# Four slots for the later modulation blocks, and token tiles fetched in turns with the first modulation row

## The edit

It does five things.

- `late_w` gets four slots instead of two, the new two behind `gs`; a load waits until the unit four before it has been used. The four semaphores are the two of before and two of the token tiles'. SP issues the first four units at the end of group 0, and then in each group `f` the units of four ahead, a quarter before the weights of `f+2` and the rest behind the sums' stores.
- The units of a group (as many as before in every group) are spread over eight windows instead of four, two ahead of each of the ring's blocks; in the groups with eight units the last window stands behind the `u` sum that S4 waits for.
- The turns of the first six half vectors stay after S1 of the group that ends them; the other eight move to the group after it (14 to 21 instead of 13 to 20), and `late_acc` is used in turns there. Each turn also waits for ACT's `silu` of bank A. The last group's `late_gains` and the turn of their vectors move behind the `u` sum and the product A22.
- In the prologue SP issues two token tiles and two pieces of the first modulation row in turns; PE does the same, two `turn_in` and two `ada_mm`, then turns the row, then the context tiles, and then multiplies the second row. `raw_load(1)` goes behind the context store.
- `xc_turn` moves to a place of its own, and the wait for its store from DVE's operands to ACT in group 0, ahead of its first write there.

```diff
+LATE_UNITS = 2 * KD * (NMOD - NEARLY)
+def late_first(f):
+    n = max(0, f - LATE_FROM)
+    return min(4 * n if n < 2 * LATE_BOTH else 8 * (n - LATE_BOTH), LATE_UNITS)
+def late_turns(f):
+    last, now, after = late_first(f - 1), late_first(f), late_first(f + 1)
+    if now < after <= 8 * LATE_BOTH and after % 8 == 0:
+        return after // 8 - 1
+    return now // 8 - 1 if last < now and now > 8 * LATE_BOTH else None
...
-        late_w = [at(f"late_w{s}", ADA + 2048 * s, [P, NT]) for s in range(2)]
+        late_w = [at(f"late_w{s}", off, [P, NT]) for s, off in enumerate((ADA, ADA + 2048, GREG + 20480, GREG + 22528))]
...
-        xc_turn = at("xc_turn", ADA, [P, KD, CTX])
-        mod_row = at("mod_row", GREG, [2, NEARLY, D])
-        sq_out = at("sq_out", GREG + 8192, [P, D])
+        xc_turn = at("xc_turn", GREG, [P, KD, CTX])
+        mod_row = at("mod_row", GREG + 16384, [2, NEARLY, D])
+        sq_out = at("sq_out", piece(9), [P, D])
...
-            for k in range(KD):
-                ada_load(1, k)
+            for t in range(0, NKT, 2):
+                tile_load(t)
+                tile_load(t + 1)
+                if t < NB:
+                    ada_load(1, t)
+                    ada_load(1, t + 1)
             raw_load(0)
             for k in range(KD):
                 sp.wait_ge(ada_used, k + 1)
                 ada_load(0, k)
-            raw_load(1)
             sp.wait_ge(x_even, NKT)
             sp.wait_ge(x_odd, NKT)
             sp.dma_start(xc_scr, xc_turn[:, :, :].rearrange("p k n -> p (k n)")).then_inc(xc_out, 16)
+            raw_load(1)
...
-                if u >= 2:
-                    sp.wait_ge(late_mul, late_ops(u - 1))
+                if u >= 4:
+                    sp.wait_ge(late_mul, late_ops(u - 3))
...
+            def late_loads(f, w0, w1):
+                n = late_first(f + 1) - late_first(f)
+                for u in range(late_first(f) + 4 + w0 * n // 8, late_first(f) + 4 + w1 * n // 8):
+                    if u < LATE_UNITS:
+                        late_load(u)
             for f in range(NF):
...
-                late_loads(mine)
+                late_loads(f, 0, 2)
                 if f + 2 < NF:
                     sp.wait_ge(lo_set, BLOCKS * (f + 1))
                     raw_load(f + 2)
...
                 if f == LATE_FROM - 1:
                     sp.wait_ge(op_lo, 28)
-                    late_loads(2)
+                    for u in range(4):
+                        late_load(u)
+                late_loads(f, 2, 8)
...
-            for m in (1, 0):
-                for k in range(KD):
-                    ada_mm(m, k)
-                ada_turn(m)
+            for t in range(0, NB, 2):
+                turn_in(t)
+                turn_in(t + 1)
+                ada_mm(1, t)
+                ada_mm(1, t + 1)
+            ada_turn(1)
+            for n in range(NB, NKT + 2):
+                turn_in(n)
+            pe.wait_ge(mod_set, 1)
+            for k in range(KD):
+                ada_mm(0, k)
+            ada_turn(0)
...
-                if late_of(f):
-                    late_turn(f)
+                if late_turns(f) is not None:
+                    pe.wait_ge(silu_a, 2 * f + 2)
+                    late_turn(late_turns(f))
+
+                pe.wait_ge(lo_set, b + 7)
+                pe.wait_ge(y_out, 3 * f + 3)
+                product(f, A22, b + 6, Y, False).then_inc(used, 1)
                 if f == NF - 1:
                     pe.wait_ge(vec_set, 2)
...
+                if f == 0:
+                    act.wait_ge(xc_out, 16)
...
-            dve.wait_ge(xc_out, 16)
...
-                if k == 0 and grp > 0:
-                    dve.wait_ge(late_turned, grp)
+                if k == 0 and grp > 0:
+                    dve.wait_ge(late_turned, grp if grp <= LATE_BOTH else grp - 1)
...
                 late_window(f, 0)
+                late_window(f, 1)
                 blocks_to(b + 2 + RING_N)
-                late_window(f, 1)
+                late_window(f, 2)
+                late_window(f, 3)
                 blocks_to(b + 3 + RING_N)
-                late_window(f, 2)
+                late_window(f, 4)
+                late_window(f, 5)
                 blocks_to(b + 4 + RING_N)
-                late_window(f, 3)
+                late_window(f, 6)
+                if late_first(f) < KD * LATE_BOTH:
+                    late_window(f, 7)
                 blocks_to(b + 5 + RING_N)
...
                 blocks_to(b + 6 + RING_N)
-                late_read(f)
+                if late_first(f) >= KD * LATE_BOTH:
+                    late_window(f, 7)
+                if late_turns(f) is not None:
+                    late_read(f)
+                if f == NF - 1:
+                    late_gains()
                 blocks_to(b + 7 + RING_N)
```

More of the change, by code:

```diff
@@ L496, in _, with tile_load @@
             sp.dma_start(ident[:, :], T["ident"]).then_inc(ident_in, 16)
-            for t in range(NKT):
+            def tile_load(t):
                 src = T["x"][t * P:(t + 1) * P, :] if t < NB else T["ctx"][(t - NB) * P:(t - NB + 1) * P, :]
@@ L549, in late_load @@
                 c0 = m * D + h * NT
[L550 to L557, removed]
+                sp.dma_start(late_w[u % 4][:, :], T["w_ada"][k * P:(k + 1) * P, c0:c0 + NT]).then_inc(late_in[u % 4], 16)
+            def late_loads(f, w0, w1):
[3 more added lines that the diff above has]
+                        late_load(u)
             for f in range(NF):
-                per = late_of(f + 1)[2] // 4 if f + 1 < NF and late_of(f + 1) else 0
-                mine = late_of(f)[2] // 4 if late_of(f) else 0
                 if f > 0:
@@ L782, in late_turn @@
                         z = TURN_AT + 2 * (4 * s + d)
-                        mm = pe.matmul(ps[:, BANK_A, z:z + 2], late_acc[s][:, d * P:(d + 1) * P], ones[:, 0:2], start=False, stop=True, skip_group_check=True)
+                        acc_of = late_acc[s if grp < LATE_BOTH else grp % 2]
+                        mm = pe.matmul(ps[:, BANK_A, z:z + 2], acc_of[:, d * P:(d + 1) * P], ones[:, 0:2], start=False, stop=True, skip_group_check=True)
                 mm.then_inc(late_turned, 1)
             def turns_before(f):
-                return sum(1 for z in range(f) if late_of(z) and late_of(z)[1] + late_of(z)[2] == KD)
+                return sum(1 for z in range(f) if late_turns(z) is not None)
             for f in range(NF):
@@ L1183, in _ @@
             tile_stat(0)
-            for n in range(NKT + 2):
-                if n + 1 < NKT:
-                    tile_stat(n + 1)
+            for n in range(NB):
+                tile_stat(n + 1)
                 turned_even(n)
+            tile_stat(NKT - 1)
             def row_copy(m):
@@ L1224, in _ @@
             row_copy(1)
-            act.wait_ge(x_odd, NKT + 2)
+            for n in range(NB, NKT + 2):
+                turned_even(n)
             act.wait_ge(x_even, NKT + 2)
+            act.wait_ge(x_turned, 2 * NKT + 4)
             act.wait_ge(gain_set, 1)
@@ L1575, in _ @@
             tile_diag(0)
-            for n in range(NKT + 2):
-                if n + 1 < NKT:
-                    tile_diag(n + 1)
+            for n in range(NB):
+                tile_diag(n + 1)
                 turned_odd(n)
+            tile_diag(NKT - 1)
             def row_copy(m):
@@ L1627, in _ @@
             gain(0, ROW_G1, 1).then_inc(gain_set, 1)
+            for n in range(NB, NKT + 2):
+                turned_odd(n)
             dve.wait_ge(gain_set, 1)
@@ L1700, in late_unit @@
                     else:
-                        dve.scalar_tensor_tensor(late_acc[s][:, :], late_w[u % 2][:, :], cond[:, k, s:s + 1], late_acc[s][:, :],
+                        dve.scalar_tensor_tensor(acc_of[:, :], late_w[u % 4][:, :], cond[:, k, s:s + 1], acc_of[:, :],
                                                  ALU.mult, ALU.add).then_inc(late_mul, 1)
             def late_window(f, w):
-                if late_of(f):
-                    grp, u0, n = late_of(f)
-                    for k in range(u0 + w * n // 4, u0 + (w + 1) * n // 4):
-                        late_unit(grp, k)
+                n = late_first(f + 1) - late_first(f)
```

90 lines of the change are left out of this document (35 added, 55 removed).

## What the kernel has to compute

```python
cond_lat, cond_ctx = silu(c), silu(c_ctx)[None]
mod_lat = (cond_lat @ w_ada + b_ada).reshape(1, 9, 1024)
mod_ctx = (cond_ctx @ w_ada + b_ada).reshape(1, 9, 1024)

def macaron_ffn(x, mod, base, g, w_in, w_out):
    h = rms_norm(x, g) * (1 + mod[:, base + 1]) + mod[:, base]
    hu = h @ w_in                      # 1024 x 5632
    a, u = hu[..., :2816], hu[..., 2816:]
    return x + 0.5 * mod[:, base + 2] * ((silu(a) * u) @ w_out)

x = macaron_ffn(x, mod_lat, 0, g_ffn1, w_ffn1_in, w_ffn1_out)
ctx = macaron_ffn(ctx, mod_ctx, 0, g_ffn1, w_ffn1_in, w_ffn1_out)
# mixer with mod 3, 4, 5; second feed-forward block with mod 6, 7, 8; last norm
```

## The kernel as it stood

| what | us |
|---|---|
| three runs | 1455.63, 1467.0, 1533.47 |
| their median | 1467.0 |
| the profiled execution | 1456.5 |
| its span on the slowest core, 7 | 1454.4 |
| spans of the cores | 1438.6 to 1454.4 |
| PE, DVE, ACT busy on core 7 | 1254.7, 873.8, 566.7 |

### Profiler output for the unedited kernel

The page is one execution under the profiler, slowest core; times in us unless marked ns, Lnnn a source line. Parts: engine busy times, 40 slices in busy tenths (PEclk is TensorE's granted clock), DMA queues, the critical chain, the costliest instruction groups (busy, mean ns, idle before and its releaser), DMA issues.

```text
span 1454.4 us, 16808 instructions; the slowest of 8 cores (1438.6 to 1454.4 us)
## 1 busy us (share of the span) xinstructions
PE 1254.7 (86%) x6432; PEld 1055.4 (73%) x6432; DVE 873.8 (60%) x1270; ACT 566.7 (39%) x910; POOL 49.4 (3%) x34
## 2 busy tenths in 40 slices
PE   5859999999999877787887599999999798987897
PEld 5148787787877666666676598788888697875776
DVE  3386565655655444444452358588664956878776
ACT  6353232222322222222222254344454535667565
POOL 0000000000000000000000000012110500000000
PEclk9969999999999888888888799999999999998989
DMA  8603334323423333434325913244432452349994
GB/s 267 203 14 106 98 110 129 110 76 109 147 92 98 105 127 105 127 105 127 105 83 153 318 58 94 81 123 128 132 117 73 119 179 96 116 137 307 302 317 166
DMA packets 129811, 198.58 MB, mean 137 GB/s; under 512 B 8486, under 2 KB 64932, under 8 KB 129476
## 3 DMA queue, kind: packets, MB, share of 16 engines
q1 hardware_dynamic: 129460, 196.90, 43.4%
q0 software_dynamic: 272, 0.61, 0.1%
HBM read 172.82 MB, written 24.66 MB: 136 GB/s over the span
## 4 chain that ended last, share of the span: by engine, by line
PE 57%; DMA 18%; DVE 13%; issue 4%; ACT 4%; SPq 3%; DVEq 0%; ACTq 0%
PE ps L725 17%; PE ps L726 17%; PE ps L727 17%; DMA late_w<-in_w_ada_dram 10%; DMA strip<-in_w_ffn_out_dram 4%; DVE wlo L1906 3%; DVE late_acc L1701 3%; PE ps L783 2%; PE ps L718 1%; SPq L541 1%; DMA strip<-in_w_ffn_in_dram 1%; PE ps L733 1%; DMA g_scr<-gs 1%; PE ps L1033 1%; ACT whi L1379 1%
## 5 line engine op out<-in xcount | busy, mean ns | idle before, releaser
L725 PE MATMUL ps<-opH,wH 128*128 128x512 f32 x616 | 260.2, 422 | 8.6 <-issue 8.0
L726 PE MATMUL ps<-opL,wH 128*128 128x512 f32 x616 | 255.9, 415 | 0.0
L727 PE MATMUL ps<-opH,wL 128*128 128x512 f32 x616 | 255.0, 414 | 0.0
L1906 DVE TENSOR_TENSOR wlo<-strip,whi 128x1024 fp32r<-128x1024 f32 x118 | 151.3, 1311 | 35.6 <-ACT whi L1379 34.9
L1701 DVE SCALAR_TENSOR_TENSOR late_acc<-late_w,cond,late_acc 128x512 f32<-128x512 f32 x140 | 101.3, 749 | 112.3 <-DMA late_w<-in_w_ada_dram 111.1
L725 PEld LDWEIGHTS ps<-opH,wH 128*128 128x128 f32 x616 | 125.9, 204 | 35.7 <-issue 9.2
L727 PEld LDWEIGHTS ps<-opH,wL 128*128 128x128 f32 x616 | 124.1, 201 | 30.5
L1379 ACT ACTIVATE whi<-strip 128x1024 fp32r<-128x1024 f32 x118 | 123.4, 1056 | 57.9 <-PE ps L727 19.1
L726 PEld LDWEIGHTS ps<-opL,wH 128*128 128x128 f32 x616 | 125.2, 203 | 26.3
L1600 DVE TENSOR_TENSOR wL<-wr,wH 128x512 fp32r<-128x512 f32 x121 | 85.1, 708 | 91.8 <-ACT wH L1214 91.1
L1214 ACT ACTIVATE wH<-wr 128x512 fp32r<-128x512 f32 x121 | 75.5, 631 | 159.1 <-PE ps L727 132.3
(11 more groups left out here) (317 smaller groups left out, 2382.1 us busy)
## 6 DMA issues: line engine op xcount, KB each, us to landing
late_w<-in_w_ada_dram SPq DMA_DIRECT2D x112, 256.0 KB, 4.1
strip<-in_w_ffn_in_dram SPq DMA_DIRECT2D x44, 512.0 KB, 14.2
g_raw<-g_scr SPq DMA_DIRECT2D x35, 512.0 KB, 3.5
strip<-in_w_in_dram SPq DMA_DIRECT2D x32, 512.0 KB, 4.7
ra<-in_w_ffn_in_dram SPq DMA_DIRECT2D x22, 512.0 KB, 5.6
ru<-in_w_ffn_in_dram SPq DMA_DIRECT2D x22, 512.0 KB, 7.0
g_scr<-gs SPq DMA_DIRECT2D x44, 256.0 KB, 6.2
wr<-in_w_ffn_out_dram SPq DMA_DIRECT2D x22, 512.0 KB, 11.8
```

The lines of the kernel that those rows point to most:

```text
L725: pe.matmul(out, lh, rh, start=start, stop=False, skip_group_check=shared)
L726: pe.matmul(out, lh, rl, start=False, stop=False, skip_group_check=shared)
L727: return pe.matmul(out, ll, rh, start=False, stop=stop, skip_group_check=shared)
L1906: dve.tensor_tensor(slo[split_of(p)[0]][:, :], strip[raw_of(p)[0]][:, :], shi[split_of(p)[0]][:, :].bitcast(F32), ALU.subtract).then_inc(s ...
```

## Measured

The kernel now needs 9.2% less time.

The changed kernel takes 1325.7 us (median of 1325.3 to 1326.4) against 1461.4 beside it: a ratio of 0.9084, with an interval of 0.9033 to 0.9135. Later measurements of the same kernel gave 1330.1 and 1330.7.

What follows compares the result with a forecast made beforehand. PE, busy 86%, was taken to lose 140.9 us of the loop to turns. From 1456.5 us: loop gain 122, last group cost 1, prologue gain 9.4, giving 1326 us; range 1305 to 1366.

Steps and rivals of the forecast that it cites:

- The place of the bound: In the group loop, a turn costs its wait, itself at 1.2 GHz and slow matmuls behind: 140.9 us in all.
- rival E: At the first six turns, DVE and not the transfers is late: 39 us more, 1365 us; chance 0.03.
- The turns at full clock: In the loop, six long turns take 1.9 us each and seven short ones 0.95, 18 us together.
- No wait at the first six turns: After S1 of their groups, the first six turns no longer wait (bound 0.5 us each, 3 in all).
- The `u` sum late in the even late groups: In four even groups of 13 to 20, loads behind stores delay S4's sum: at most 0.3 us each, 1 taken.
- Last group: In group 21, the last turn waits for the same ScalarE work, then runs at low clock: cost 1 us.
- The prologue: Before the loop, DVE's chain of operands starts at 53.0 us instead of 62.40: gain 9.4 us.
- A: In the loop, the clock still falls at every turn: 57 instead of 18 us, 1365 us; chance 0.10.
- C: In the later groups, loads stay late by traffic despite four slots: 83 us more, 1409 us; chance 0.04.
- D: In the loop, SP's queue outlasts a group and PE starves: 1478 us at 33 us a period; chance 0.02.
- B: In the loop, eight densely multiplying cores get less clock: 54 us more at 0.91, 1380 us; chance 0.07.

Runs made afterwards that it cites:

- the first try of the moved copy: ScalarE's first copy of group 0 placed ahead of its last operands, against the changed kernel: median 1339.1 us, ratio 0.9103, lowest run 1319.5 us.

## Looking back

### Why the prediction came out as it did, step by step

The forecast was 1326 us, the result is 1325.7. That they agree to 0.3 us is luck: the same kernel took 1330.1 and 1330.7 later, and the misses of the terms below cancel. One step gave a gain to two edits of which one is enough, and some sizes were off.

- *The place of the bound* (a turn's wait, the turn, and low-clock matmuls behind it) held. With two units ahead all three are back in the six long turns, at 40 us: the 39 that rival E charged.
- *The turns at full clock.* Forecast 1.9 and 0.95 us, measured 1.70 and 0.81: over six long and seven short ones 15.9 instead of 18. The groups were 25.4 us rather than 25.3, which takes 2 us back. Loop 551.7, forecast 550.
- *No wait at the first six turns.* It held: no idle time stands before any of them. DVE still waited 23.6 us for transfers, where under 20 was forecast; 17.2 of 25.3 us busy leaves it room for that, and PE did not wait.
- *The `u` sum late in the even late groups.* The right groups: on core 7 of a later profile of this kernel the periods of groups 14, 16 and 18 are 26.7, 27.9 and 27.8 us, and those of the groups between them 26.3. The size, 1 us, is that of the slowest core of the profile after (1.0 us, 2 waits); the later core 7 waited 2.8 us in three, more than the 2 us named as a sign of being wrong. With fewer loads ahead this is the wait that grows, to 8.8 us (three ahead, core 0) and 17.0 (two, core 4); with the turns back in their groups it is the turns that wait.
- *Last group.* The turn at 1.2 GHz after the wait for ScalarE came as worked out (6.51 us of idle, then 1.73 us). The +1 can't be found: from the last copy to `u` to the end it was 678.1 us before and is 676.3 now.
- *The prologue: the size held, but the new order was not needed for it.* Each step of the sum came as worked out: PE ends the row's product at 45.95 (forecast 45.3) and the last turn at 52.8 (52.3), DVE's operands start at 53.80 (53.0), and the loop 8.8 us earlier (9.4). But the working went over the new order, the six tiles and eight pairs on PE, as if that order brought the early start. With the old order the start is at 54.08. The earlier trace rows said so already: the store went out at 52.58, so the tiles were turned by then in the old order, and dropping the wait was the whole of it.

Of the rivals, A (the clock falls at every turn) is ruled out by the 0.23 us behind 157.78; where it was low behind a turn in the experiments, PE had waited ahead of that turn (2.46 and 2.72 us in the rows above). C and D did not come: DVE's longest wait for a load is 3.9 us, and PE waits for no weights. C's price was mis-sized besides: with loads two units ahead, late throughout, the later groups cost 24 us (64 less the 40 of the six long turns) and not 83, since the moved turns no longer wait. The loads do land later than before, 4.9 us by the median instead of 4.1, with 131 GB/s in the loop instead of 107:

```profile
DMA to landing us min/median/max: 2.6/4.9/7.2
```

B, less clock with all cores dense, did not come in the changed kernel's profile: 1.00 over 550 us, and 1.00 from 100 to 640 us on each of the eight cores. The Trainium skill (TensorE: Matmul & The Clock Gate, Seeing it yourself) would have three dense cores of a die at 13/16 of the clock while the load lasts; eight dense cores at 1.00 disagree with that. But a lower clock of that kind came in other executions, the changed kernel's too, and is taken up below.

### What to carry to other kernels

A wait on TensorE in a dense stretch costs more than its length: the turns cost 140.9 us of the loop where the waits' column had 77.7 and the turns at full clock take 15.9, so rank waits by the periods that they lengthen. Prefetch depth and the place where a result is used are two answers to one lateness: try the second alone before counting both, since each takes most of what the other would. And when one edit drops a wait and another moves the work behind it, look in the chain where that wait began: the engine was ready by then, without the second edit.

### What the runs showed of the hardware

In six of the thirteen profiles a pair of neighbouring cores worked for a time at a granted clock of 0.81. Four times it was in the loop, for some 150 to 180 us, and then came full clock again: cores 6 and 7 with two units ahead, 2 and 3 with three and with the turns back, 0 and 1 in the first try of the moved copy. Three times it was in the last 110 to 130 us of a core's span: cores 0 and 1 of the kernel before, 6 and 7 with the wait back, and 4 and 5 with two units ahead. The windows of cores 0 and 3 with three units ahead:

```profile
100.00:240.00 140.00, 140.00 (x741) 119.45 (x740) 90.65 (x146) 44.67 (x86) 0.00 (x0) 1.00 0.40 117
```

```profile
100.00:240.00 140.00, 140.00 (x658) 122.03 (x658) 78.12 (x125) 41.45 (x78) 0.00 (x0) 0.80 0.35 105
```

PE is busy all through on both. The 0.80 of this stretch is not a mix of the two levels, 1.2 and 2.4 GHz: core 3's matmuls start neither 0.23 nor 0.43 but 0.26 us apart, without a pause:

```profile
120.63 0.43 PE L728 MATMUL ps<-opH,wH 128*128 128x512 f32 x1
120.89 0.43 PE L729 MATMUL ps<-opL,wH 128*128 128x512 f32 x1
121.16 0.43 PE L730 MATMUL ps<-opH,wL 128*128 128x512 f32 x1
```

From the first to the sixth copy to `u` core 3 took 147.9 us (95.52 to 243.37) and core 0 130.5 (92.57 to 223.08): 17.3 us. The Trainium skill (TensorE: Matmul & The Clock Gate, Seeing it yourself) gives 13/16, 0.81, for a limit of a whole die; the figure is that of these stretches, but here two cores of a die had it and the other two 1.00 at the same time. Other executions, of which no trace was kept, look alike in their mean clocks: in one of the changed kernel's fourteen (1350.4 us) cores 2 and 3 have 0.944 and 0.942, as with three units ahead, and in one of the kernel before (1542.5 us) all four cores 4 to 7 have 0.79 to 0.81. So rival B is ruled out for the profiled execution and not for all, and the kernel before has such stretches too. What picks the cores, and what ends such a stretch, was not tried.
